# A decoder trunk: decay and rate rows of mixer B per half block, edge copies on another engine, and a new order of streams

**Profiler page.** How to read it: one execution, slowest core, us unless ns; L and a number is a source line. 1 busy time by engine, 2 the same in 40 slices (tenths; PEclk the granted TensorE clock), 3 DMA queues, 4 the chain that set the end, 5 groups by cost and what they waited for, 6 DMA issues and landing times.

```text
span 2085.2 us, 63288 instructions; the slowest of 8 cores (2072.0 to 2085.2 us)
## 1 busy us (share of the span) xinstructions
PE 1802.1 (86%) x22938; PEld 1061.3 (51%) x22938; DVE 1356.4 (65%) x2685; ACT 1228.1 (59%) x2567; POOL 418.5 (20%) x530
## 2 busy tenths in 40 slices
PE   4788888888988899899988888888888889989997
PEld 2345665456555644444444555554655565444444
DVE  1567666665767557777556666577566775677666
ACT  3566776666576646642456665756666764656223
POOL 0023233332333300000002322323133330000000
PEclk9899999899999999999989999989998999999999
DMA  8220001101002363431560100110100225335116
GB/s 198 61 42 2 18 3 42 28 2 34 22 20 40 77 204 108 132 76 24 159 179 16 22 3 3 33 52 3 34 23 17 38 55 193 112 86 149 28 39 227
DMA packets 66737, 135.66 MB, mean 65 GB/s; under 512 B 9728, under 2 KB 21376, under 8 KB 62848
## 3 DMA queue, kind: packets, MB, share of 16 engines
q1 hardware_dynamic: 60384, 94.47, 13.7%
q0 software_dynamic: 6048, 37.15, 9.9%
HBM read 126.69 MB, written 42.04 MB: 81 GB/s over the span
## 4 chain that ended last, share of the span: by engine, by line
PE 60%; ACT 13%; DVE 12%; issue 10%; DMA 1%; SPq 1%; DVEq 0%; POOL 0%; ACTq 0%; POOLq 0%
PE p L1224 37%; PE py L1246 3%; DVE hT L1830 3%; ACT L1526 3%; PE p L1318 2%; PE p L1483 2%; PE p L1329 2%; PE p L1455 1%; ACT work L1552 1%; PE p L1303 1%; PE p L1280 1%; PE p L1246 1%; ACT work L1542 1%; PE p L1337 1%; PE px L1372 1%
## 5 line engine op out<-in xcount | busy, mean ns | idle before, releaser
L1224 PE MATMUL p<-hT,ws 128*128 128x512 bf16 (+2 forms) x4176 | 817.4, 350 | 54.5 <-DVE hT L1830 26.0
L1224 PEld LDWEIGHTS p<-hT,ws 128*128 128x128 bf16 x4176 | 376.6, 101 | 407.1 <-issue 112.6
L1526 ACT ACT_TABLE_LOAD x195 | 250.2, 1283 | 4.7 <-PEq L2364 1.1
L2239 POOL TENSOR_TENSOR Hp<-Hsum,eend 128x128 f32<-128x128 f32 x128 | 64.8, 506 | 531.4 <-DVE Hsum L1961 531.3
L1563 ACT ACTIVATE work<-work 128x512 bf16<-128x512 f32 (+1 forms) x200 | 106.4, 560 | 108.3 <-DVE work L1839 34.7
L1638 ACT CAST work<-p 128x512 bf16<-128x512 f32 (+1 forms) x168 | 96.5, 577 | 89.1 <-PE p L1318 86.7
L1224 PE MATMUL p<-yTa,ws 128*128 128x512 bf16 (+1 forms) x640 | 144.9, 349 | 0.2
L1224 PE MATMUL p<-yTb,ws 128*128 128x512 bf16 (+1 forms) x640 | 144.6, 349 | 0.0
L1790 DVE SCALAR_TENSOR_TENSOR work<-p,der,work 128x512 f32<-128x512 f32 (+1 forms) x130 | 86.7, 667 | 81.2 <-ACT work L1542 79.1
L1839 DVE TENSOR_TENSOR work<-work,p 128x512 f32<-128x512 f32 (+1 forms) x160 | 93.2, 604 | 66.8 <-PE p L1224 60.5
L1542 ACT ACTIVATE work<-p,prm 128x512 f32<-128x512 f32 (+1 forms) x130 | 81.6, 628 | 89.5 <-PE p L1224 72.8
(11 more groups left out here) (206 smaller groups left out, 3558.3 us busy)
## 6 DMA issues: line engine op xcount, KB each, us to landing
xd<-work SPq DMA_DIRECT2D x96, 256.0 KB, 2.5
work<-xd SPq DMA_DIRECT2D x96, 256.0 KB, 5.6
work<-xT SPq DMA_DIRECT2D x64, 256.0 KB, 6.2
ws<-w_even POOLq DMA_DIRECT2D x14, 1024.0 KB, 8.0
ws<-w_odd POOLq DMA_DIRECT2D x14, 1024.0 KB, 7.8
yT<-work SPq DMA_DIRECT2D x32, 256.0 KB, 2.2
ws<-w_even POOLq DMA_DIRECT2D x8, 768.0 KB, 7.9
Hs<-swkv SPq DMA_DIRECT2D x8, 512.0 KB, 3.6
```

The source lines that it names most:

```text
L1224: ins = mm(M.ps[ps[0]][:, cols], lhsT=M.WS[slot[0]][:, w0 + k * 128:w0 + (k + 1) * 128], rhs=src(k, sl), start=k == 0, stop=k == 7)
L1526: e.add_instruction(mybir.InstLoadActFuncSet(name=M.nc.get_next_instruction_name(), engine=mybir.EngineType.Activation, act_func_set_id=fu ...
L2239: tt(out=M.Hp[:, 2 * pg:2 * pg + 2, :], in0=M.Hsum, in1=en, op=ALU.mult).then_inc(*B.on("pool_c", ("Hp",) + key))
```

**Starting point.**

- time, median of 3 runs: 2081.41 us (2076.22 to 2083.4)
- profiled execution's own time: 2086.59 us
- its span, slowest core: 2085.2 us (the eight cores: 2072.0 to 2085.2)
- busy PE / DVE / ACT / POOL: 1802.1 / 1356.4 / 1228.1 / 418.5 us
- mean granted TensorE clock by core: 0.950 to 0.959
- chain that ended last, by engine: PE 60%, ACT 13%, DVE 12%, issue 10%

**Reference program.**

```python
def token_shift(q, prev, mu):
    prev_seq = jnp.concatenate([prev[:, None].astype(q.dtype), q[:, :-1]], axis=1)
    return q + mu * (prev_seq - q), q[:, -1]

def wkv7_scan(r, decay, k, v, kk, a, S0):
    def step(S, inp):
        r_t, w_t, k_t, v_t, kk_t, a_t = inp
        sa = jnp.einsum('bhij,bhj->bhi', S, -kk_t)
        S = (S * w_t[:, :, None, :] + sa[..., None] * (kk_t * a_t)[:, :, None, :]
             + v_t[..., None] * k_t[:, :, None, :])
        return S, jnp.einsum('bhij,bhj->bhi', S, r_t)
    ...
# in even_layer:
    shifted, new_shift = token_shift(shift_in, shift_prev, shift_mu)
    ...
    w_log = (-jax.nn.softplus(-(w0 + jnp.tanh(wl) @ w2)) - 0.5).astype(jnp.float32)
    decay = jnp.exp(-jnp.exp(w_log))
    a = jax.nn.sigmoid(a0 + al @ a2)
    ...
    kk = kk / jnp.maximum(jnp.sqrt(jnp.sum(kk * kk, axis=-1, keepdims=True)), 1e-12)
    k = k * (1 + (a - 1) * k_a)
```

**Change tried.**

- The decay row `fw` moves from one row in SBUF into the last quarter of the weight slot of its channel pair, so each half has its own; the rate row `fa` gets one copy for each half. `pairs` and `prep_open` let a half open its decays when the same half of the item before is through (j3 for `fw`, j2 for `fa`). The weight slot is given back at the last j3, no longer at the last projection.
- The step p2 on GpSimd makes w+1 by a multiply and an add, the form that its second instruction had, instead of a single add.
- The copy of the last column of the shift row into `sc` moves from ScalarE to GpSimd; the next user of `qs` waits for it.
- Rounds 5 and 6 of the chunk inversion leave out the first 16 and 32 columns of each chunk, which are zero there.
- RANKS, ORDER, some WAYS and SWITCH are set anew, so all engines' orders differ; the six banks of the PSUM ring become views of one tensor.

```diff
-        self.fr, self.fk, self.fv, self.fw, self.fa, self.fkk, self.fm = (part(512) for _ in range(7))
+        self.fr, self.fk, self.fv, fa1, fa0, self.fkk, self.fm = (part(512) for _ in range(7))
+        self.fa = [fa0, fa1]
...
+    def fw(self, t):
+        return self.WS[t["slot"][0]][:, 3072:4096].bitcast(F32)
...
-    "p1": "P.32", "pt": "A1.32", "p2": "G2.3", "p3": "V1.3", "p4": "A1.15", "p5": "G.41",
-    "k0": "P1.8", "k1": "A.85|V.1", "kx": "V.75", "k2": "A.72", "ks": "P.3", "k3": "A1.15", "k4": "V.75",
+    "p1": "P.32", "pt": "A1.32", "p2": "G1.35", "p3": "V1.3", "p4": "A1.15", "p5": "G.41",
+    "k0": "P1.8", "k1": "A.58 G.2|V.1", "kx": "V.75", "k2": "A.72", "ks": "P.3", "k3": "A1.15", "k4": "V.75",
...
-ORDER = ((0, 1, 2, 4, 3), (0, 4, 1, 2, 3))
-RANKS = dict(chains=2.27, schains=3.16, sepis=4.01, epis=2.89, batches=0.14, lora=1.98, joins=3.18, k=2.38, decays=4.07, r=0.67,
-             v=5.03, mixlock=0.16, mixearly=4.05, mixlate=5.82, mixper=1.25, out=6.02, adds=0.86, norms=0.44, odd=2.18, d1=3.86,
-             mixC=4.05, gates=5.14, oddout=4.2, oddadds=3.42, oddnorms=1.33, first=1.8)
+ORDER = ((0, 1, 4, 2, 3), (4, 0, 1, 2, 3))
+RANKS = dict(chains=3.69, schains=4.43, sepis=4.71, epis=2.9, batches=0.14, lora=3.92, joins=3.18, k=1.19, decays=5.52, r=4.95,
+             v=5.29, mixlock=0.38, mixearly=0.28, mixlate=5.88, mixper=1.25, out=5.87, adds=1.02, norms=0.6, odd=3.72, d1=1.13,
+             mixC=2, gates=2.36, oddout=4, oddadds=1.57, oddnorms=1.71, first=2.25)
-SWITCH = 1.45
+SWITCH = 1.49
...
+    def carried(self, ev):
+        held, self.same["carry"] = self.same.get("carry"), ev if ev[3] < NTB - 1 else None
+        return held
...
+DBL = ("w", "a")
+def own(name, q, of=None):
+    return name + "_%d" % q if (of or name) in DBL else name
...
-            done = (lambda k, last=last, first=it["n"] + q == 0: first or P.did(k, *last))
+            back = (L, it["n"] - 1, q)
+            done = (lambda k, of=None, last=last, back=back, first=it["n"] + q == 0, begin=it["n"] == 0:
+                    (begin or P.did(k, *back)) if of in DBL else first or P.did(k, *last))
...
-        yield from until(P, lambda: done("j3") and P.did("lora", L, it["tb"]) and P.banks(2))
+        yield from until(P, lambda: done("j3", "w") and done("j2", "a") and P.did("lora", L, it["tb"]) and P.has(L, ("b", 2 * it["pg"] + q)) and P.banks(2))
...
-        last = it["lastitem"] and it["loads"][q] == 3
-        st = P.step(x + "0", P.since, ps=bank, slot=slot, last=last, **kw)
-        if last:
-            P.give(slot)
-        yield st
+        yield P.step(x + "0", P.since, ps=bank, slot=slot, **kw)
...
         st = mark(P, P.step("j3", P.since, **kw))
         P.leave(t["bon"])
+        if it["lastitem"]:
+            P.give(t["slot"])
...
+def lead(w, r):
+    return 0 if w["it"]["smp"] else {5: 16, 6: 32}.get(r, 0)
...
-                        ins = mm(b[-1][hp, u * CH:(u + 1) * CH], lhsT=N[hp, u, :], rhs=NR[hp, u, 0, :] if r == 1 else NTT[hp, 1, u, :],
+                        ins = mm(b[-1][hp, u * CH + t0:(u + 1) * CH], lhsT=N[hp, u, :], rhs=NR[hp, u, 0, :] if r == 1 else NTT[hp, 1, u, t0:],
...
-        if nseg == 1:
-            act.wait_ge(("qs",) + qs, ("edge",) + qs)
-            e.copy(out=M.sc[:, chunk:chunk + 1], in_=q3[:, 0, sl:sl + 1]).then_inc(*B.on("act_shift", ("sc", L, chunk, tb)))
...
-                tt(out=T[:, 0:U, :], in0=seg(M.ps[ps[0]][:, 0:U * CH], CH), in1=T[:, 0:U, :], op=ALU.add).then_inc(
+                tt(out=T[:, 0:U, t0:], in0=seg(M.ps[ps[0]][:, 0:U * CH], CH)[:, :, t0:], in1=T[:, 0:U, t0:], op=ALU.add).then_inc(
...
+    def carry(tb, chunk, L, qs):
+        g0, n, nseg, sl = TBS[tb]
+        if nseg == 1:
+            pool.wait_ge(("qs",) + qs, ("edge",) + qs)
+            e.tensor_copy(out=M.sc[:, chunk:chunk + 1], in_=M.qs[:, sl:sl + 1]).then_inc(*B.on("pool_shift", ("sc", L, chunk, tb)))
...
-            ts(out=M.fw[:, 0:n], in0=M.fw[:, 0:n], scalar1=1.0, scalar2=None, op0=ALU.add).then_inc(
+            ts(out=M.fw(it["t"][q])[:, 0:n], in0=M.fw(it["t"][q])[:, 0:n], scalar1=1.0, scalar2=1.0, op0=ALU.mult, op1=ALU.add).then_inc(
```

More of the change, by code:

```diff
@@ L282, in __init__ @@
         self.xb = [part(4096).rearrange("p (k t) -> p k t", k=8) for _ in range(2)]
-        self.ps = {n: nc.alloc_psum_tensor(n, [128, 512], F32).ap() for n in RING + ("px", "py")}
+        self.ring = nc.alloc_psum_tensor("p", [128, 512 * len(RING)], F32).ap().rearrange("p (b n) -> p b n", b=len(RING))
+        self.ps = {n: nc.alloc_psum_tensor(n, [128, 512], F32).ap() for n in ("px", "py")}
+        self.ps.update((n, self.ring[:, j, :]) for j, n in enumerate(RING))
         FO = -CB_COLS
@@ L306, in yf, with two @@
         return self.sY.rearrange("p q t -> p (q t)") if w["it"]["smp"] else self.g0[:, 0:n]
+    def two(self, ps):
+        a, b = [RING.index(x[0]) for x in ps]
+        return self.ring[:, a:b + 1:b - a, :]
     def ext(self, smp):
@@ L680, in gen_lora @@
         held = P.same.get("gates")
-        kw = dict(L=L, tb=tb, slot=P.slot[L, "lora"], ps=bank, qs=P.turn("qs"), dst=P.turn("r"), last=tb == NTB - 1, held=held)
+        kw = dict(L=L, tb=tb, slot=P.slot[L, "lora"], ps=bank, qs=P.turn("qs"), qheld=P.carried(("sc", L, 12, tb)), dst=P.turn("r"), last=tb == NTB - 1, held=held)
         st = P.step("lora", P.since, tb == NTB - 1, **kw)
@@ L703, in prep_open @@
     for name in ("w", "a", "k", "v", "kk", "m"):
-        t[name] = P.turn(name)
-    t["m2"] = P.turn("m")
+        t[name] = P.turn(own(name, q))
+    t["m2"] = P.turn(own("m", q))
     t["fk"] = P.turn("fk%d" % q)
[L707 to L710, removed]
+    t["slot"] = P.slot[it["L"], ("b", 2 * it["pg"] + q)]
+    t["eLx"] = P.turn(own("eLx%d" % it["smp"], q))
+    t["wheld"], t["paheld"] = P.same.get(own("KF", q, "w")), P.same.get(own("pa", q, "kk"))
+    P.same[own("KF", q, "w")] = ("KF",) + it["id"] + (q,)
+    P.same[own("pa", q, "kk")] = ("pa",) + it["id"] + (q,)
     return t
@@ L739, in gen_decays @@
         yield mark(P, P.step("p3", P.since, **kw))
-        yield from until(P, lambda: it["prev"] is None or P.did("chain", L, it["prev"]))
+        yield from until(P, lambda: it["prev"] is None or P.did("chain", L, it["prev"]), lambda: done("j2", "eLx1"))
         yield P.step("p4", P.since, **kw)
@@ L748, in gen_part @@
         n, run = it["n"], ("b", 2 * it["pg"] + q)
-        yield from until(P, lambda: done(need) and P.did("lora", L, it["tb"]) and P.banks(1) and P.has(L, run),
+        yield from until(P, lambda: done(need, x) and P.did("lora", L, it["tb"]) and P.banks(1) and P.has(L, run),
                          lambda: x != "v" or n < 1 or P.did("matrices", L, n - 1, q),
@@ L753, in gen_part @@
         if x == "r":
-            t["r"] = P.turn("r")
+            t["r"] = P.turn(own("r", q))
         slot = P.slot[L, run]
         bank = P.bank()
-        it["loads"][q] += 1
-        last = it["lastitem"] and it["loads"][q] == 3
-        st = P.step(x + "0", P.since, ps=bank, slot=slot, last=last, **kw)
-        if last:
-            P.give(slot)
-        yield st
+        yield P.step(x + "0", P.since, ps=bank, slot=slot, **kw)
         yield from until(P, lambda: not P.shifting)
@@ L765, in gen_part @@
         qs = P.turn("qs")
+        kw["qheld"] = P.carried(("sc", L, 4 * "rkv".index(x) + 2 * it["pg"] + q, it["tb"]))
         yield P.step(x + "1", P.since, ps=bank, qs=qs, **kw)
@@ L774, in gen_part @@
             yield P.step("k2", P.since, b=b, **kw)
-            yield from until(P, lambda: P.banks(1) and done("j3"))
+            yield from until(P, lambda: P.banks(1) and done("j3", "m") and done("j2", "kk"))
             bank = P.bank()
@@ L1046, in even_streams @@
             it = dict(L=L, pg=pg, tb=tb, smp=smp, n=len(items), id=(L, len(items) + 2), nh=1 if smp else 2, cw=2 if smp else 4,
-                      w={}, t={}, own={}, loads=[0, 0], made=[0, 0], opens=tb == 0, closes=tb == 3, lastitem=tb == order[-1])
+                      w={}, t={}, own={}, made=[0, 0], opens=tb == 0, closes=tb == 3, lastitem=tb == order[-1])
             it["buf"] = 2 if smp else sum(not x["smp"] for x in items) % 2
@@ L1261, in pe_program @@
             pe.wait_ge(prior(s["ps"]))
-            proj(s["ps"], s["slot"], "rkv".index(k_[0]), h, span(it["tb"]), slice(0, TBS[it["tb"]][1]),
-                 over(s["slot"]) if s["last"] else None)
+            proj(s["ps"], s["slot"], "rkv".index(k_[0]), h, span(it["tb"]), slice(0, TBS[it["tb"]][1]))
         elif k_ in ("ks", "jb"):
@@ L1334, in pe_program @@
                 pe.wait_ge(prior(last))
+                t0 = lead(w, r)
                 for u in range(U):
                     for hp in HP:
-                        ins = mm(b[-1][hp, u * CH:(u + 1) * CH], lhsT=N[hp, u, :], rhs=NR[hp, u, 0, :] if r == 1 else NTT[hp, 1, u, :],
+                        ins = mm(b[-1][hp, u * CH + t0:(u + 1) * CH], lhsT=N[hp, u, :], rhs=NR[hp, u, 0, :] if r == 1 else NTT[hp, 1, u, t0:],
```

(43 more changed lines are left out.)

**Forecast.** It took the even layers as bound by how closely mixer B's preparation, chunk matrices and state chains follow one another. About 84 us removed, some 28% reaching the end, gave 24 us and 2057 us, range 2025 to 2087 us.

**Effect.** The changed kernel takes 2065.07 us (median of 4 runs) against 2082.40 us of the kernel before. The intervals of two ratios together leave 9 to 10 us either way on a difference against the changed kernel, and 3 to 6 us on the others (an estimate, as if the errors were independent). The profiled execution took 2059.93 us; its spans are 2038.1 to 2058.9 us by core.

A forecast was written before the change was run, and what follows sets the result against it.

The forecast's parts named there:

- share of 28%: Whole kernel: of about 84 us of engine time and waiting removed, some 28% reaches the end, 24 us.
- edge copies: Token shift: 104 short copies go from ScalarE to GpSimd, freeing 19.9 us of work and 24.8 us of waiting, 44.7 us.
- freed halves: Preparation in the even layers: separate decay and rate rows let the second half start decays before the first joined; no size.
- Where the kernel is bound: Even layers: no engine is full; how closely mixer B's chains follow one another is the bound; up to about 330 us are waits.
- 133 us of filler: TensorE in the even layers: keep matmuls fill 133 us, where a shorter or freer preparation lets real work be placed.
- The add: GpSimd step p2: add 1538 ns, multiply and add 619 ns; 32 times 0.92 us, 29 us, leave the path to the scan.
- The columns left out: VectorE sums of two rounds: a quarter and a half left out, estimated at some 10 us of VectorE time.
- The new order "inside that sum": Engine orders set anew: their effect was counted within the 24 us, with no size of its own.
- The feared losses: Later projections (slots held until last join) and shifts waiting on GpSimd's copy: some 5 us at eight places, giving 2098 us.

**Why the prediction was nearly right in size, and wrong in how it was made up.**

The change made the kernel 1.0% faster: 2065.07 us against 2082.40 us, ratio 0.9899 (0.986 to 0.9938), about 21 us. The prediction said 2057 us and a gain of 24 us. That the two are so close is luck: the largest effect had no term in its sum, a loss of 34 us was not in it either, and its share of 28% was far from the 72% of the one removed piece whose worth stood clear of noise.

**The main cause** is that each half of an item (a block of tokens and a group of two channel pairs) has its own decay and rate rows, so its preparation need not wait for the half before it. Taking that freedom out of the plan alone, with rows, code and priorities left in place, made the kernel 46 us slower in the new order, with the priorities of the changed kernel (2105.73 us, ratio 1.0121), and 45 us slower in the old order, with those of before (ratio 1.0164 against 0.9949). In the new order the loss stands in the two stretches from the first step of the state's chain to the next odd layer: on core 4, whose span grew by 38.6 us, they grew by 43.0 us and were again as long as before the change (591.7 and 615.6 us; 589.3 and 615.1 us before; 568.5 and 595.8 us after). Moving the edge copies (the last column of each shift row) to GpSimd is the second part that this schedule needs: with them alone back on ScalarE the kernel lost 32 us (2091.53 us, ratio 1.0052).

In the old order the ratios make a chain that adds up. Everything in the change but the freed halves and the new priorities: 34 us slower. The freed halves on top: 45 us faster. The new priorities on top: about 10 us faster. That is the gain of 21 us. The freed halves are the one part shown to carry it, and what costs the 34 us stays open.

- **Where the kernel is bound: right in place, not in means.** The prediction took the even layers' chains of small steps for the limit, with no engine full, and the time came out of those stretches (the last odd layer kept its 303 us). It also held that real work would take the place of filler. That is hardly seen on core 4: the filler matmuls went from 199.6 to 195.8 us and TensorE's idle time from 283.1 to 278.9 us; of the other 20 us by which the span fell, some 8 are shorter projections and the rest could not be assigned. Its 133 us of filler was the whole span's, of one bank alone; the even stretches held 175.3 us in all.
- **Edge copies, 44.7 us of ScalarE, of which 28% were let through: too low for this schedule.** Undoing them cost 32 us, 72% of that. The share of ScalarE in the chain of waits (13%) was the wrong scale. ScalarE runs in order, and inside the state's chain TensorE waits for two of its casts at each step; with the copies back, and ScalarE idle for 37.9 us in front of them (25.4 us of it for VectorE's edge), those waits grew from 34.6 to 48.6 us on core 4, half of that core's loss. Before the change they were 33.8 us with the copies on ScalarE, so what the move took out of the old schedule is not shown.
- **The add, 29 us at the same 28%, so 8 us: not contradicted.** The engine time was there (1635 ns against 756 ns with the single add put back alone), but undoing it moved the kernel by 5 us, which is not clear of noise. GpSimd is busy for 406.7 of 2057.2 us on core 4, so a shorter step probably lengthens its next wait; that was not followed up.
- **The columns left out, 10 us of VectorE: the engine time was right, its worth is open.** VectorE's two sums fell from 686 to 553 and 419 ns, 12.5 us together. TensorE gained nothing. All three small parts undone together cost 41 us, the copies alone 32 and the add alone 5, so some 4 us are left over for the columns, less than the noise; they were not undone alone.
- **The freed halves had no term: the step that failed.** The prediction named them in one sentence and then let 28% of 84 us of removed work through. With the removed work and all else of the change but without them, in the old order, the kernel was 34 us slower than before; their 45 to 46 us were the largest single effect of the change's parts and had been priced at nothing.
- **The new order "inside that sum": half right.** On the old kernel the new priorities, without the new modelled durations, cost 57 us (2138.9 us, ratio 1.0275). The change with the old priorities gained 11 us (2071.75 us, ratio 0.9949), so with the change the new ones bring about 10 us more, give or take 9. Part of it can be seen: table loads of 1283 ns go from 195 to 179, but only with both, as they are 203 with the new order alone, 191 with the change alone in the old order, 193 in the new order and 197 in the old with the halves bound. That the loads cause those 10 us was not tested.
- **The feared losses do not show as waits, yet something in the change costs.** The prediction feared later projections, as the weight slots come back only after the last join, and shifts waiting for GpSimd's copy. TensorE waited for even weights for 8.1 us before and 9.3 us after on core 4 (6.8 us on the slowest core after), and before its shifts ScalarE waited for GpSimd for 0.5 us in all. But the run that kept all of the change except the freed halves and the new priorities lost 34 us, with 7.2 us of waiting for even weights. Whether the held slots work through the plan, by pushing steps back in it without a wait that a trace shows, or the changed modelled durations do, was not tested.

Undone one at a time in the new order, the pieces come to far more than the gain: 46 us and 41 us undone, 21 us gained. A likely reason, argued and not shown, is that a list of instructions fixed ahead is fitted to one set of dependences and durations, and that taking out one part leaves the others laid out for something that is not there. Each undone part shows what this schedule loses without it, which can be more than it adds. The same holds in part for the 46 and 45 us of the freed halves, since neither of the two kernels with the halves bound had its priorities searched anew: the kernel before, with priorities set for bound halves, takes 2082 us. How much such a search would win back stays open.

**What to carry to other kernels.**

Where no engine is full and the work is an order laid ahead, price a change by the dependence that it cuts inside the limiting stretch, not by a share of the engine time that it removes: a copy of 0.19 us that waits on another engine, in the queue of the engine which the chain needs, cost 32 us over 104 places in this schedule, and 28 us of real work on a waiting engine cost about 5, not clear of noise. Give each freed buffer a term of its own. And never judge priorities apart from the dependences that they were set for: the same ones were worth some 10 us in one kernel and minus 57 in the other. Last, measure the rest of a change without its main part too: here that run showed a loss of 34 us that the total hides.

**What the runs showed of the hardware that was not expected.**

A single add of a constant on GpSimd, 128x512 f32, took 1635 ns, and a multiply and add by constants in the same place, in the same order of instructions, 756 ns. One operation more was half the time: over the 32 instructions GpSimd was busy for 52.3 us with the add alone and for 24.2 us with both.

Matmuls with fewer columns were hardly cheaper. The rounds that lost a quarter and a half of their columns, core 3 of the changed kernel:

```profile
L1368 PE MATMUL p<-work 64*64 64x64 bf16 x608 | 18.3, 195 | 6.1 <-issue 4.4 <-DVE work L1975 1.0 <-DVE work L1950 0.5
L1368 PE MATMUL p<-work 64*64 64x48 bf16 x512 | 13.9, 188 | 0.9 <-DVE work L1969 0.7
L1368 PE MATMUL p<-work 64*64 64x32 bf16 x512 | 13.8, 182 | 4.9 <-DVE work L1975 4.9
```

13.9 and 13.8 us over 512 matmuls are 27 ns of busy time each for 48 and for 32 columns, against 30 ns for the 64 columns of the first row, and all 1632 take 46.0 us, as before the change (45.9 us). The Trainium skill, "TensorE: Matmul & The Clock Gate", section "Wait — 56ns, not 53.3ns?", states that matmuls never start less than about 25 ns apart however few columns they have; the trace agrees. What shrank was the sum on VectorE behind them, here on core 4 before the change and after:

```profile
L1946 DVE TENSOR_TENSOR work<-p,work 128x512 bf16<-128x512 f32 x64 | 43.6, 686 | 19.1 <-PE p L1337 18.3
...
L1975 DVE TENSOR_TENSOR work<-p,work 128x384 bf16<-128x384 f32 x32 | 17.7, 553 | 17.9 <-PE p L1368 10.3 <-PE px L1394 3.0 <-PE px L1388 2.4
L1975 DVE TENSOR_TENSOR work<-p,work 128x256 bf16<-128x256 f32 x40 | 16.8, 419 | 11.5 <-PE p L1368 10.0 <-PE px L1394 1.3
```
